# Ten of twelve chunks of each half's modulation map moved from TensorE to VectorE dot products

## The chip, the core and the metric

The program runs on one NeuronCore of a Trainium2 chip. The metric is the device time of one launch in microseconds, as the median of the runs; lower is better.

## What is computed

Four layers act on 512 latent and 128 context tokens of width 1024. Each layer has a token mixer (attention, pooling, Fourier, attention) and a gated feed-forward part, and both are modulated by six vectors per layer and per stream. These come from a small linear map of the conditioning vector, and this change is about that map:

```python
def ada_mods(cond, w, b):                        # w: 1024 x 6144 per layer
    mod = (jax.nn.silu(cond) @ w + b)[:, None, :]
    return jnp.split(mod, 6, axis=-1)            # sh1, sc1, g1, sh2, sc2, g2

for i in range(DEPTH):
    sh1, sc1, g1, sh2, sc2, g2 = ada_mods(cond, ada_w[i], ada_b[i])
    h = modulate(rmsnorm(x, norm_mix[i]), sh1, sc1)
    x = x + g1 * mixer(h)
    h = modulate(rmsnorm(x, norm_ffn[i]), sh2, sc2)
    x = x + g2 * conv_ffn(h, ffn_w_in[i], ffn_conv_w[i], ffn_conv_b[i], ffn_w_out[i])
```

conv_ffn multiplies h by w_in (1024 x 5632), convolves each column with three taps along the tokens, gates one half with SiLU of the other, and multiplies by w_out (2816 x 1024). There are two conditioning vectors, c for the latent tokens and c_ctx for the context tokens, so the map is a product with two rows only: per layer 24 MB of weights and hardly any arithmetic.

## The kernel before, in words

**Layout.** Features lie on the 128 partitions and the 642 token columns along the free axis, so x is 8 tiles of 128 x 642. Each product is made in units. A unit is one 128-column block of a weight matrix against all tokens: it runs over k tiles (8 for the up-projection, 11 for a half of the down-projection), with five matmuls in each k tile (lines 515 to 519), because every fp32 operand is split into a high and a low part. ScalarE makes the high part w_hi of a unit's weights (line 896), VectorE the low part w_lo (line 1200). Both have two buffers, as have w_raw and the PSUM banks. So unit u+2 can start only when VectorE has done two things for unit u: taken it out of PSUM (`taken`) and made w_lo of unit u+2 (`lo_made`).

**The feed-forward part.** It comes in two halves of the hidden width for each layer. A half is 22 up-projection units (11 pairs of gate and value) and then 8 down-projection units. For every up unit VectorE, in `up_step`, rescales the result out of PSUM (lines 1341, 1334, 1343), makes w_lo of unit u+2, waits for ScalarE to pad and to apply the middle tap (lines 1139, 1144), and adds the two outer taps (lines 1566, 1568). After the second unit of a pair it also makes the gated product and its split f (lines 1574, 1580, 1581). ScalarE applies the SiLU (line 1150) after the first unit of the pair and ahead of the second unit's tail copy (line 901). In the down-projection VectorE's `update` adds the unit to x (line 1363, with line 1334 for the tail) and makes w_lo. The last k tiles of the first down unit need the last f. Each engine runs its instructions in the written order.

**The modulation map.** The weights of the next layer's map are computed during this layer's feed-forward part, 12 chunks of 256 columns in each half (`NCH` = 24 for a layer). A chunk is one DMA of 1 MB into one of two `ada_w` buffers and one `ada_multiply` (line 629): 16 short matmuls on TensorE between two units, which gather in a PSUM bank. A chunk follows units 1, 3, 5 and so on, and two stand behind unit 21. At the end of the half `ada_copy`, `ada_turn` (line 639) and `ada_add` bring the rows onto the partitions and add the bias. The last layer has no next one, so its two halves carry no chunk. The first layer's own map is computed at the start and during its attention.

**DMA.** All transfers are issued from SyncE's queue, in written order; each waits for the buffer that it fills.

**Attention.** VectorE adds the mask and takes the row maximum with one instruction that has an accumulator output (line 1475), for 40 work items of a layer. Of the five token blocks the fourth, `nb` 3, worked on 512 columns, of which 384 hold keys.

Of the kernel before, what the change touches and what calls it, by code (L numbers as in the profile page):

```python
# [57 lines left out]
FIRST_PAIRS = FIRST_CHUNKS // 2  # L58
COND_COLS = 62
# [33 lines left out]
def build(nc, t):  # L93
    with ExitStack() as ctx:
# [14 lines left out]
        ada_rows = sb("ada_rows", [P, AW])  # L109
        cond_act = sb("cond_act", [P, KT, COND_COLS])  # L110
# [17 lines left out]
        tail_low = [sb(f"tail_low{s}", [P, TAIL]) for s in range(2)]  # L128
# [31 lines left out]
        with ExitStack() as a:  # L160
# [6 lines left out]
            band = sb("band", [P, 512], F32, a)  # L167
# [71 lines left out]
        cond_in = sem("cond_in")  # L239
        ada_mm = sem("ada_mm")  # L240
# [111 lines left out]
        def _(sp):  # L352
# [16 lines left out]

            def chunk_rows(c):  # L370
                return t["ada_w"][c].rearrange("p (k c) -> p k c", k=KT)
# [17 lines left out]
            sp.dma_start(conv[:], t["conv"]).then_inc(conv_in, 16)  # L389
            sp.wait_ge(ada_mm, FIRST_CHUNKS)  # L390

            for layer, kind in enumerate(KINDS):
# [30 lines left out]
                for half in range(2):  # L423
# [6 lines left out]
                    c0 = NCH * (layer + 1) + half * NCH // 2  # L430

                    with sp.Fori(0, HALF // 2) as i:
                        for n in range(4):
                            load_unit(i * 4 + (ub + n), n % 2, KT, looped(t["w_in"], KT, i * 4 + (up_row + n)))
                            if n % 2 and layer + 1 < DEPTH:
                                if kind == "pool":
                                    sp.wait_ge(pool_done, KT)
                                c = i * 2 + (c0 + n // 2)
                                load_chunk(c, n // 2, looped(t["ada_w"], KT, c))
                    load_units(ub + 2 * HALF - 2, 2)  # L440
                    if layer + 1 < DEPTH:
                        for c in range(c0 + HALF - 1, c0 + HALF + 1):
                            load_chunk(c, c % 2, chunk_rows(c))

                    with sp.Fori(0, KT // 2) as i:
                        for n in range(2):
                            load_unit(i * 2 + (ub + 2 * HALF + n), n, HALF,
                                      looped(t["w_out"], HALF, i * 2 + ((2 * layer + half) * KT + n)))
                    if half and layer + 1 < DEPTH and KINDS[layer + 1] == "pool":

                        sp.wait_ge(ada_mm, NCH * (layer + 2))
# [9 lines left out]
        def _(pool):  # L461
# [7 lines left out]
            for s in range(2):  # L469
                pool.memset(u_pad[s][:], 0.0).then_inc(setup_done, 1)  # L470
# [1269 lines left out]
```

## Time and profile before

| what | value |
|---|---|
| median of three runs | 2802.01 us (2801.58 to 2804.84) |
| profiled execution: its own time | 2805.35 us |
| profiled execution: span | 2803.6 us, mean granted TensorE clock 0.984 |
| TensorE busy | 2705.3 us, 96% |
| VectorE busy | 1691.4 us, 60% |
| ScalarE busy | 1259.5 us, 45% |
| HBM read | 274.87 MB, 99 GB/s over the span |

The span runs from the first to the last instruction; the profiled execution's time is 1.75 us longer than it. Busy shares are averages over the whole span, and only say which engine to look at. What an edit is worth is read from the stage in which it lies.

### The profile page before, as it was taken

How to read it: one execution, taken by the hardware profiler on the slowest of the kernel's cores; microseconds unless marked ns; L12 is line 12 of the kernel's file. 1: busy time of each engine (PE TensorE's matmuls, PEld its weight loads, DVE VectorE, ACT ScalarE, POOL GpSimd, SP SyncE). 2: the span in 40 equal slices, each digit the busy share in tenths (PEclk: the TensorE clock that was granted, in tenths of full speed). 3: DMA queues.
4: the chain of work that ended last, by engine and by line, in shares of the span. 5: the costliest groups of instructions: out<-in, count | busy, mean ns of one | idle time of the engine just before them, and what ended most of it. 6: DMA issues, size and time to landing. Idle time of an engine off the chain costs nothing.

```text
span 2803.6 us, 45744 instructions
## 1 busy us (share of the span) xinstructions
PE 2705.3 (96%) x17088; PEld 2448.3 (87%) x17088; DVE 1691.4 (60%) x3134; ACT 1259.5 (45%) x2205; POOL 123.9 (4%) x146
## 2 busy tenths in 40 slices
PE   6989999999998999999899999999998999999999
PEld 5966898998998899989879889998997789999999
DVE  3788467547736773565433775477467947754772
ACT  3478355324425552343323553244245935532441
POOL 1000100000011000000101000000100010000000
PEclk9999999999999999999899999999999999999999
DMA  6233244233421442343202433343221012222222
GB/s 262 60 110 121 84 150 143 93 126 129 139 72 68 135 149 92 137 137 120 75 1 68 137 134 110 108 143 136 67 83 43 2 46 61 75 87 63 70 84 79
DMA packets 62466, 280.35 MB, mean 100 GB/s; under 512 B 7392, under 2 KB 9568, under 8 KB 49632
## 3 DMA queue, kind: packets, MB, share of 16 engines
q1 hardware_dynamic: 62304, 278.05, 29.3%
q8 instruction: 119, 1.95, 0.3%
q14 instruction: 43, 0.35, 0.0%
HBM read 274.87 MB, written 3.15 MB: 99 GB/s over the span
## 4 chain that ended last, share of the span: by engine, by line
PE 80%; DVE 11%; ACT 4%; issue 3%; DMA 1%; DVEq 0%; SPq 0%; ACTq 0%; POOL 0%
PE ps L517 17%; PE ps L515 14%; PE ps L516 13%; PE ps L518 13%; PE ps L519 9%; PE ps L629 3%; PE ps L732 2%; PE ps L718 2%; PE ps L831 2%; ACT conv_out L1144 1%; DVE conv_out L1568 1%; DVE conv_out L1566 1%; PE ps L703 1%; PE ps L576 1%; DVE prob L1475 1%
## 5 line engine op out<-in xcount | busy, mean ns | idle before, releaser
L517 PE MATMUL ps<-h,w_hi 128*128 128x512 f32 x1768 | 701.2, 397 | 0.0
L515 PE MATMUL ps<-h,w_hi 128*128 128x386 f32 x1768 | 612.9, 347 | 11.5 <-DVE h L1271 4.9
L516 PE MATMUL ps<-h,w_hi 128*128 128x386 f32 x1768 | 603.5, 341 | 0.0
L518 PE MATMUL ps<-h,w_lo 128*128 128x386 f32 x1768 | 599.5, 339 | 0.0
L901 ACT ACTIVATE tail_low<-ps 128x256 f32<-128x256 f32 x281 | 107.3, 382 | 926.5 <-PE ps L519 926.5
L519 PE MATMUL ps<-h,w_lo 128*128 128x256 f32 x1768 | 503.7, 285 | 0.0
L519 PEld LDWEIGHTS ps<-h,w_lo 128*128 128x128 f32 x1768 | 334.1, 189 | 79.8
L1200 DVE TENSOR_TENSOR w_lo<-w_raw,w_hi 128x1024 fp32r<-128x1024 f32 (+1 forms) x288 | 377.8, 1312 | 31.4 <-ACT w_hi L896 26.8
L515 PEld LDWEIGHTS ps<-h,w_hi 128*128 128x128 f32 x1768 | 339.6, 192 | 42.1 <-issue 28.6
L896 ACT ACTIVATE w_hi<-w_raw 128x1024 fp32r<-128x1024 f32 (+1 forms) x288 | 323.5, 1123 | 42.1 <-DVE x L1363 21.6
L1363 DVE SCALAR_TENSOR_TENSOR x<-ps,mods,x 128x385 f32<-128x385 f32 (+2 forms) x102 | 58.1, 581 | 462.6 <-PE ps L519 440.3
L516 PEld LDWEIGHTS ps<-h,w_hi 128*128 128x128 f32 x1768 | 336.6, 190 | 0.0
L517 PEld LDWEIGHTS ps<-h,w_hi 128*128 128x128 f32 x1768 | 334.8, 189 | 0.0
L518 PEld LDWEIGHTS ps<-h,w_lo 128*128 128x128 f32 x1768 | 334.2, 189 | 0.0
L1566 DVE SCALAR_TENSOR_TENSOR conv_out<-u_pad,conv,conv_out 128x642 f32<-128x642 f32 x176 | 156.4, 889 | 208.8 <-ACT conv_out L1144 208.8
L517 PE MATMUL ps<-f,w_hi 128*128 128x512 f32 x660 | 260.5, 395 | 0.0
L1139 ACT ACTIVATE u_pad<-scaled 128x512 f32<-128x512 f32 x352 | 178.9, 557 | 143.1 <-DVE scaled L1343 135.6
L515 PE MATMUL ps<-f,w_hi 128*128 128x386 f32 x660 | 225.0, 341 | 4.1 <-DVE f L1581 3.2
L516 PE MATMUL ps<-f,w_hi 128*128 128x386 f32 x660 | 224.5, 340 | 0.0
L518 PE MATMUL ps<-f,w_lo 128*128 128x386 f32 x660 | 222.2, 337 | 0.0
L1341 DVE TENSOR_TENSOR scaled<-ps,rstd 128x386 f32<-128x386 f32 x200 | 111.7, 558 | 136.4 <-PE ps L519 135.1
L519 PE MATMUL ps<-f,w_lo 128*128 128x256 f32 x660 | 186.5, 283 | 0.0
(149 smaller groups left out, 3677.5 us busy)
## 6 DMA issues: line engine op xcount, KB each, us to landing
ada_w<-in_ada_w SPq DMA_DIRECT2D x90, 1024.0 KB, 5.6
w_raw<-in_w_in SPq DMA_DIRECT2D x176, 512.0 KB, 3.6
w_raw<-in_w_out SPq DMA_DIRECT2D x64, 704.0 KB, 4.1
w_raw<-in_w_qkv SPq DMA_DIRECT2D x24, 512.0 KB, 3.6
w_raw<-in_w_o SPq DMA_DIRECT2D x16, 512.0 KB, 3.6
first_w<-in_ada_w SPq DMA_DIRECT2D x6, 1024.0 KB, 14.6
w_raw<-in_w_fnet SPq DMA_DIRECT2D x8, 512.0 KB, 3.6
x<-in_x SPq DMA_DIRECT2D x1, 2568.0 KB, 10.4
```

The source lines that it names most:

```text
L515: pe.matmul(main, wh, b[:, 0, 0:MAIN], start=first, stop=False)
L516: pe.matmul(main, wh, b[:, 1, 0:MAIN], start=False, stop=False)
L517: pe.matmul(wide, wh, b[:, :, MAIN:NT], start=first, stop=last, skip_group_check=True)
L518: pe.matmul(main, wl, b[:, 0, 0:MAIN], start=False, stop=last)
L519: return pe.matmul(wide[:, 0:TAIL], wl, b[:, 0, MAIN:NT], start=False, stop=last, skip_group_check=True)
L629: mm = pe.matmul(out[0][32 * j:32 * j + 32, :], cond_act[:, 4 * r + j, bass.ds(b * 2, ROW_COLS)], weights[:, 4 * r + j, :], start=(first a ...
L896: act.activation(w_hi[par][:, 0:k, :], w_raw[par][:, 0:k, :], ACT.Copy).then_inc(hi_made, 1)
L901: act.activation(tail_low[par][:], ps[:, 2 * par + 1, TAIL:2 * TAIL], ACT.Copy).then_inc(tail_copied, 1)
L1139: op = act.activation(u_pad[par][:, at + 1:at + 1 + n], scaled[par][:, at:at + n], ACT.Identity, bias=scaled[par][:, SHIFT_AT[cnd]:SHIFT_A ...
L1200: dve.tensor_tensor(w_lo[par][:, 0:k, :], w_raw[par][:, 0:k, :], w_hi[par][:, 0:k, :].bitcast(F32), ALU.subtract).then_inc(lo_made, 1)
L1341: dve.tensor_tensor(scaled[par][:, 0:MAIN], ps[:, 2 * par, 0:MAIN], rstd[:, 0:MAIN], ALU.mult)
L1566: own.link(dve.scalar_tensor_tensor(conv_out[par][:], u_pad[par][:, 0:NT], cw(0), conv_out[par][:], ALU.mult, ALU.add))
```

## The change

For each half, TensorE keeps 2 of the 12 chunks. The other 10 chunks (20 tiles of 128 outputs) become dot products on VectorE. The host passes the weights transposed (`ada_t`), so that one output column of the map lies on one partition, and the two conditioning vectors repeated on all partitions (`cond_wide`, 1 MB, loaded once, SiLU applied once by ScalarE). A tile of 128 outputs then takes two instructions over 1024 elements, one for each conditioning vector, that multiply and sum into an accumulator output, and one small addition of the bias. The product itself is thrown away: the first goes into PSUM banks 4 and 5, the second over its own input.

Eight tiles of a half are done in the up-projection (`up_dots`), one after the first unit of each of the first six pairs and of pairs 6 and 8, with a buffer `row_w` of their own. Six pairs of tiles are done in the down-projection (`down_dots`), after each of the first six updates, in the two `ada_w` buffers. The loops over the up units are cut into one of three and one of two turns.

Apart from that the tail of a unit is copied into the buffer in which it is then added (`tail_low` is gone), and in the attention `nb` 3 now works on 384 columns with a wider `band` table.

```diff
+PE_CHUNKS = 2
+UP_ROWS = 8
+DOWN_PAIRS = (NCH - CT * PE_CHUNKS - UP_ROWS) // 2
...
+            def load_up_row(k, layer, half):
+                sp.wait_ge(row_used, k + (rows_in(layer, half) + 1))
+                sp.dma_start(row_w[:], row_of(k, layer, half)).then_inc(row_in, 16)
+
+            def load_down_rows(j, layer, half):
+                sp.wait_ge(row_used, rows_in(layer, half) + UP_ROWS + max(j - 1, 0) + 1)
...
                         for n in range(2, 2 * HALF):
                             unit(ub + n, n % 2, KT, h_tiles, None, (ub + n) // 2)
-                            if n % 2 and n < 2 * HALF - 1:
+                            if n % 2 and n // 2 < PE_CHUNKS:
                                 b = n // 2
                                 ada_multiply(batch, b, b % 2, chunk_turn(c0 + b))
-                        ada_multiply(batch, HALF - 1, (HALF - 1) % 2, chunk_turn(c0 + HALF - 1))
-                        ada_multiply(batch, HALF, HALF % 2, chunk_turn(c0 + HALF))
...
+            def up_dots(k, layer, half):
+                r = k + rows_in(layer, half)
+                tile = k + (24 * half + CT * PE_CHUNKS)
+                dve.wait_ge(wide_made, 1)
+                dve.wait_ge(row_in, k * 16 + (UP_ROWS * (2 * layer + half) * 16 + 16))
+                dve.wait_ge(row_put, r + 1)
+                ada_dots(row_w[:], 0).then_inc(row_used, 1)
+                dve.wait_ge(row_used, r + 2)
...
+                dve.tensor_tensor(dst, dots[:, 0, :], bias, ALU.add).then_inc(row_put, 1)
+
+            def down_dots(j, par, turn, layer, half):
...
+                op = ada_dots(down_row(par)[:, 0, :], 0)
+                op.then_inc(pair_half, 1)
+                dve.wait_ge(pair_half, j + (DOWN_PAIRS * (2 * layer + half) + 1))
+                ada_dots(down_row(par)[:, 1, :], 1).then_inc(row_used, 1)
+                dve.wait_ge(row_used, r + 2)
...
+            def ada_dots(row, n):
+                dve.tensor_tensor_reduce(
+                    out=ps[:, INV_LAT:INV_CTX + 1, :].rearrange("p b n -> p (b n)"), in0=row,
+                    in1=cond_wide[:, 0, :], scale=1.0, scalar=0.0, op0=ALU.mult, op1=ALU.add,
+                    accum_out=dots[:, n, 0:1])
+                return dve.tensor_tensor_reduce(
+                    out=row, in0=row, in1=cond_wide[:, 1, :], scale=1.0, scalar=0.0,
+                    op0=ALU.mult, op1=ALU.add, accum_out=dots[:, n, 1:2])
...
-                    with dve.Fori(0, HALF // 2) as i:
-                        own.enter(i, 6)
-                        for n in range(4):
-                            up_step(i * 4 + (ub + n), n % 2, i * 4 + (v0 + n), i * 2 + (v0 + n) // 2,
-                                    i * 2 + n // 2, KT)
-                    own.leave(HALF // 2)
+                    for at, turns, every in ((0, 3, 2), (12, 2, 4)):
+                        with dve.Fori(0, turns) as i:
+                            own.enter(i, 6)
+                            for n in range(4):
+                                up_step(i * 4 + (ub + at + n), n % 2, i * 4 + (v0 + at + n),
+                                        i * 2 + (v0 + at + n) // 2, i * 2 + (at + n) // 2, KT)
+                                if n % every == 0 and not last:
+                                    up_dots(i * (4 // every) + ((6 if at else 0) + n // 2), layer, half)
+                        own.leave(turns)
...
                             update(i * 2 + (ud + 2 + n), n, i * 2 + (2 + n), gate)
                             split_lo(i * 2 + (ud + 4 + n), n, HALF)
+                            if not last:
+                                down_dots(i * 2 + (2 + n), n, i + 1, layer, half)
...
-        KEYS = ((128, 384), (0, 384), (0, 384), (0, 256), (128, 256))
-        BLOCKS = ((1, 2, 3), (0, 1, 2, 3), (0, 1, 2, 3), (0, 1, 3), (1,))
+        KEYS = ((128, 384), (0, 384), (0, 384), (128, 384), (128, 256))
+        SPAN = ((128, 512), (0, 512), (0, 512), (0, 384), (128, 256))
+        BLOCKS = ((1, 2, 3), (0, 1, 2, 3), (0, 1, 2, 3), (0, 1, 2), (1,))
```

On VectorE, in the up-projection loop, these are the rows from the outer taps of a pair's first unit to the rescaling of its second unit, before the change (ISA and REGISTER_ALU are instructions of the sequencer, for addresses and wait values):

```order
L1566 SCALAR_TENSOR_TENSOR conv_out<-u_pad,conv,conv_out 128x642
L83 ISA
L1568 ISA
L1568 SCALAR_TENSOR_TENSOR conv_out<-u_pad,conv,conv_out 128x642
L1340 REGISTER_ALU
L1341 TENSOR_TENSOR scaled<-ps,rstd 128x386
```

At the same place of the changed kernel, where line numbers are its own (ISA with names is the multiply-and-sum instruction, the one with `dots` alone reads its accumulator out):

```order
L1676 SCALAR_TENSOR_TENSOR conv_out<-u_pad,conv,conv_out 128x642
L1295 ISA
L1296 REGISTER_ALU
L1323 ISA ps,dots<-row_w,cond_wide 128x1024
L1323 ISA dots 128x1
L1327 ISA row_w,dots<-row_w,cond_wide 128x1024
L1327 ISA dots 128x1
L1298 REGISTER_ALU
L1304 ISA
L1304 REGISTER_ALU
L1304 TENSOR_TENSOR mods<-dots,ada_bias 128x2
L1450 REGISTER_ALU
```

The dot products stand between the second outer tap of unit u and the rescaling of unit u+1, so everything that VectorE does for the pair's second unit comes behind them.

On VectorE, in the down-projection loop, these are the rows of one update before the change, up to the next one:

```order
L1363 SCALAR_TENSOR_TENSOR x<-ps,mods,x 128x385
L1334 TENSOR_TENSOR tail<-ps,tail_low 128x256
L1363 ISA
L1363 SCALAR_TENSOR_TENSOR x<-tail,mods,x 128x127
L1363 ISA
L1363 SCALAR_TENSOR_TENSOR x<-tail,mods,x 128x128
L1199 REGISTER_ALU
L1200 TENSOR_TENSOR w_lo<-w_raw,w_hi 128x1408
L1348 REGISTER_ALU
```

In the changed kernel, from w_lo on:

```order
L1267 TENSOR_TENSOR w_lo<-w_raw,w_hi 128x1408
L1310 ISA
L1311 REGISTER_ALU
L1323 ISA ps,dots<-ada_w,cond_wide 128x1024
L1323 ISA dots 128x1
L1327 ISA ada_w,dots<-ada_w,cond_wide 128x1024
L1327 ISA dots 128x1
L1314 REGISTER_ALU
L1323 ISA ps,dots<-ada_w,cond_wide 128x1024
L1323 ISA dots 128x1
L1327 ISA ada_w,dots<-ada_w,cond_wide 128x1024
L1327 ISA dots 128x1
```

Here four multiply-and-sum instructions stand behind w_lo, so they come after what TensorE waits for from this unit, and ahead of the next update.

## Rows read from the trace of the kernel before

**Rows 1.** The page, part 1: busy us, share, instructions.
```profile
PE 2705.3 (96%) x17088; PEld 2448.3 (87%) x17088; DVE 1691.4 (60%) x3134; ACT 1259.5 (45%) x2205; POOL 123.9 (4%) x146
```

**Rows 2.** Windows: stretch, length, busy PE, PEld, DVE, ACT, POOL, clock, DMA, GB/s.
```profile
357.10:521.05 163.95, 163.95 (x1044) 147.54 (x1043) 118.75 (x166) 90.28 (x128) 0.00 (x0) 1.00 0.41 140
...
600.61:768.34 167.73, 167.73 (x1065) 151.18 (x1064) 119.50 (x166) 80.63 (x121) 0.00 (x0) 1.00 0.41 141
...
2335.57:2494.70 159.13, 155.69 (x869) 145.25 (x867) 117.75 (x165) 89.21 (x128) 0.00 (x0) 1.00 0.26 78
2494.70:2570.89 76.19, 76.14 (x432) 72.31 (x433) 24.18 (x41) 12.59 (x17) 0.00 (x0) 1.00 0.21 66
```

**Rows 3.** Timeline of VectorE, layer 0, second half: one pair of units.
```profile
646.51 0.56 DVE L1341 TENSOR_TENSOR scaled<-ps,rstd 128x386 f32<-128x386 f32 x1
...
650.41 0.89 DVE L1566 SCALAR_TENSOR_TENSOR conv_out<-u_pad,conv,conv_out 128x642 f32<-128x642 f32 x1 [1.31 <-ACT conv_out L1144]
651.44 0.89 DVE L1568 SCALAR_TENSOR_TENSOR conv_out<-u_pad,conv,conv_out 128x642 f32<-128x642 f32 x1
653.56 0.56 DVE L1341 TENSOR_TENSOR scaled<-ps,rstd 128x386 f32<-128x386 f32 x1 [1.23 <-PE ps L519]
...
661.81 0.56 DVE L1341 TENSOR_TENSOR scaled<-ps,rstd 128x386 f32<-128x386 f32 x1
```

**Rows 4.** Timeline of TensorE: the turning of rows, and a chunk.
```profile
525.00 0.53 PE L639 MATMUL ps<-pick,ada_rows 128*128 128x32 f32 x4
...
653.46 1.07 PE L629 MATMUL ps<-ada_w,cond_act 128*32 128x256 f32 x16
```

**Rows 5.** Timeline of VectorE, last layer, first half (no chunks).
```profile
2350.20 0.55 DVE L1341 TENSOR_TENSOR scaled<-ps,rstd 128x386 f32<-128x386 f32 x1
...
2356.99 0.43 DVE L1334 TENSOR_TENSOR tail<-ps,tail_low 128x256 f32<-128x256 f32 x1 [0.61 <-ACT tail_low L901]
...
2364.84 0.56 DVE L1341 TENSOR_TENSOR scaled<-ps,rstd 128x386 f32<-128x386 f32 x1
...
2481.15 0.55 DVE L1341 TENSOR_TENSOR scaled<-ps,rstd 128x386 f32<-128x386 f32 x1
...
2493.87 0.83 DVE L1581 TENSOR_TENSOR f<-prod,f 128x642 fp32r<-128x642 f32 x1
```

**Rows 6.** Groups of VectorE by form: busy us, mean ns, idle before.
```profile
L1200 DVE TENSOR_TENSOR w_lo<-w_raw,w_hi 128x1024 fp32r<-128x1024 f32 x224 | 273.9, 1223 | 4.9 <-ACT w_hi L896 1.6
...
L1475 DVE CUSTOM_DVE_ANT_0 prob<-ps,band 128x512 f32<-128x512 f32 x96 | 65.6, 683 | 13.5 <-PE ps L706 13.5
...
L1580 DVE TENSOR_SCALAR f<-prod 128x642 f32 x80 | 39.8, 497 | 13.1 <-DVE prod L1574 7.3
...
L1475 DVE CUSTOM_DVE_ANT_0 prob<-ps,band 128x384 f32<-128x384 f32 x32 | 17.6, 550 | 3.9 <-PE ps L706 3.9
```

**Rows 7.** Timeline of VectorE in the attention: one masked maximum.
```profile
234.13 0.69 DVE L1475 CUSTOM_DVE_ANT_0 prob<-ps,band 128x512 f32<-128x512 f32 x1 [1.05 <-PE ps L706]
...
234.75 0.08 DVE L1475 DVE_READ_ACCUMULATOR2_ANT stat<- 128x1 f32 x1
...
234.87 0.27 DVE L1482 TENSOR_SCALAR stat<-stat,neg_scale,neg_sink 128x1 f32<-128x1 f32 x1
```

**Rows 8.** Timeline of VectorE in a down-projection: two updates.
```profile
2525.28 0.62 DVE L1363 SCALAR_TENSOR_TENSOR x<-ps,mods,x 128x385 f32 x1 [6.43 <-PE ps L519]
...
2534.98 0.62 DVE L1363 SCALAR_TENSOR_TENSOR x<-ps,mods,x 128x385 f32 x1 [6.45 <-PE ps L519]
```

**Rows 9.** The page, part 6: DMA issues, median us to landing.
```profile
ada_w<-in_ada_w SPq DMA_DIRECT2D x90, 1024.0 KB, 5.6
```

**Rows 10.** Windows in the first attention, columns as in rows 2.
```profile
147.00:175.00 28.00, 20.85 (x206) 15.10 (x208) 23.13 (x85) 19.29 (x51) 1.69 (x8) 0.82 0.28 89
...
232.00:261.00 29.00, 26.32 (x308) 19.10 (x306) 24.52 (x83) 24.63 (x59) 1.35 (x7) 1.00 0.52 177
```

More of the change, by code:

```diff
@@ L109, in build @@
         ada_rows = sb("ada_rows", [P, AW])
+        cond_wide = sb("cond_wide", [P, 2, D])
+        row_w = sb("row_w", [P, D])
+        dots = sb("dots", [P, 2, 2])
         cond_act = sb("cond_act", [P, KT, COND_COLS])
@@ L436, in _ @@
                                 if kind == "pool":
                                     sp.wait_ge(pool_done, KT)
-                                c = i * 2 + (c0 + n // 2)
-                                load_chunk(c, n // 2, looped(t["ada_w"], KT, c))
-                    load_units(ub + 2 * HALF - 2, 2)
[L441 to L448, printed above, removed]
+                                load_chunk(q0 + n // 2, n // 2, chunk_rows(c0 + n // 2))
@@ new lines, in _ @@
+                        with sp.Fori(0, 2) as i:
+                            for n in range(4):
+                                load_up(i, 4, n)
+                                if n % 2:
+                                    load_up_row(i * 2 + (2 + n // 2), layer, half)
+                        with sp.Fori(0, 2) as i:
+                            for n in range(4):
+                                load_up(i, 12, n)
+                                if n == 1:
+                                    load_up_row(i + 6, layer, half)
+                    else:
+                        with sp.Fori(0, HALF // 2) as i:
+                            for n in range(4):
+                                load_up(i, 0, n)
@@ L449, in _ @@
+                    load_units(ub + 2 * HALF - 2, 2)
+                    if more:
+                        sp.wait_ge(ada_mm, q0 + PE_CHUNKS)
+                    for n in range(KT):
+                        load_units(ub + 2 * HALF + n, 1)
+                        if more and 2 <= n < 2 + DOWN_PAIRS:
+                            load_down_rows(n - 2, layer, half)
                     if half and layer + 1 < DEPTH and KINDS[layer + 1] == "pool":
-                        sp.wait_ge(ada_mm, NCH * (layer + 2))
+                        sp.wait_ge(ada_mm, chunks_in(layer + 1, 0))
+                        sp.wait_ge(row_used, rows_in(layer + 1, 0) + 1)
@@ L705, in scores @@
                             if nb < 4:
[L706 removed]
+                                mm = pe.matmul(out[:, CACHED[nb]:CACHED[nb] + P], q, ck[rows, ga, :],
+                                               start=True, stop=True)
                             mm.then_inc(s_done, 1)
@@ new lines, in down_dots @@
+            def down_dots(j, par, turn, layer, half):
+                r = j + (rows_in(layer, half) + UP_ROWS)
+                tile = j * 2 + (24 * half + CT * PE_CHUNKS + UP_ROWS)
+                dve.wait_ge(down_row_in[par], turn * 16 + (DOWN_PAIRS // 2 * (2 * layer + half) * 16 + 16))
+                dve.wait_ge(row_put, r + 1)
+                op = ada_dots(down_row(par)[:, 0, :], 0)
[3 more added lines that the diff above has]
+                dve.wait_ge(row_used, r + 2)
+                tiles = slice(tile, tile + 2) if isinstance(tile, int) else bass.ds(tile, 2)
+                dve.tensor_tensor(mods[(layer + 1) % 2][:, tiles, :], dots[:], ada_bias[:, layer + 1, tiles, :],
+                                  ALU.add).then_inc(row_put, 1)
```

90 lines of the change are left out of this document (65 added, 25 removed).

## The prediction

> **What bounds the kernel now.** The first view is the page: TensorE is busy 96% of the span and VectorE 60% [rows 1]. That invites the thought that VectorE has room for 40% more. The windows by stage say how a half of the feed-forward part is paced. TensorE is busy without a gap in the up-projections that carry chunks, and VectorE is busy 118.75 of 163.95 us there [rows 2]. Busy time is not occupied time, though, so the third view is VectorE's timeline of one pair of units. Its pair takes 15.30 us, from 646.51 to 661.81, and the only wait for TensorE in it is 1.23 us. The odd unit's work ends exactly where the next unit's begins [rows 3]. The rest of VectorE's idle time lies inside its own chain: it waits 1.31 us for ScalarE between making w_lo and the outer taps [rows 3], and nothing in its order can fill that. So VectorE occupies 15.30 - 1.23 = 14.07 us of a pair. TensorE needs 7.05 us for a unit (646.51 to 653.56), so 14.10 us for a pair, and the chunk between them makes the other 1.20 us (15.30 - 14.10), which agrees with its row of 1.07 us [rows 3, 4].
>
> The last layer shows what is left when the chunks go. There a pair takes VectorE 14.64 us (2350.20 to 2364.84), longer than 14.07, since it now runs late and waits 0.61 us for ScalarE, whose tail copy stands behind the SiLU [rows 5]. TensorE is busy only 155.69 of 159.13 us: VectorE already sets the pace by a little [rows 2]. VectorE is therefore the engine to which work can be added in an up-projection only at full price.
>
> **What the change removes.** Ten chunks a half, 60 in all, at 1.20 us: 72 us of TensorE. In the up-projection this is worth only what lies between the pace before and that of the last layer. Two chunks stay, 2.4 us a half, and lie under the wait for VectorE.
>
> **What a dot product costs.** No row has a multiply-and-sum over 1024 elements with both inputs in SBUF. The nearest is the masked maximum, also a custom instruction with an accumulator output: 683 ns for 512 elements and 550 for 384, thus 1.04 ns an element and 0.683 + 512 x 0.00104 = 1.215 us for 1024. A subtraction of two SBUF tensors of 1024 takes 1.223 us, the same [rows 6]. The readout starts 0.62 us into a 0.69 us instruction and takes 0.08 [rows 7], so each of the two occupies about 1.24 us. Behind them comes a wait for their own end (0.04 us in rows 7, and I add 0.1 for the registers in a loop) and a small addition, which I take at 0.12 net of its overlap with the next instruction. Together D = 2.48 + 0.04 + 0.10 + 0.12 = 2.74, and I use 2.7 us for a tile in the up-projection. Bounds: 2.43, if nothing but the two instructions counts, and 3.3, if each of the three joints costs 0.2 more.
>
> **The up-projection after.** Of the 11 pairs, 8 carry a dot product, 2 do not, and the last is the short one behind the loop, 2481.15 to 2494.70 or 13.55 us [rows 5]. In a pair with dots, ScalarE finishes SiLU, tail copy and w_hi while VectorE is at the dots, so I use 14.07 and not 14.64 for it. From the first rescaling to the last f that is
>
> 8 x 14.07 + 2 x 14.64 + 13.55 + 8 x 2.7 = 177.0 us.
>
> TensorE needs 21 x 7.05 + 2.4 + 10 of the 11 k tiles of the first down unit (8.8) = 159.3 us for the same stretch, so it waits for w_lo and `taken` in nearly every unit, and once more for the last f.
>
> **The down-projection after.** A unit takes 9.70 us, and VectorE waits 6.45 of it, so it occupies 3.25 us [rows 8]. Four multiply-and-sum instructions and the joints add 4 x 1.24 + 0.4 = 5.4: 8.65 us, which fits. They stand behind w_lo, so TensorE doesn't wait for them. If that cover were gone (over 6.45 us of dots) each of six units would cost the difference. The stretch then lasts as in the last layer, 76.19 us [rows 2], plus 0.53 for turning the rows [rows 4]: 76.7.
>
> **The sum.** A first half lasts 163.95 us and 79.56 more (521.05 to 600.61) = 243.5 now, and 177.0 + 76.7 = 253.7 after: +10.2. A second half starts without VectorE being late: 167.73 + 79.56 = 247.3 now and 253.7 after: +6.4 [rows 2]. Three layers: 3 x (10.2 + 6.4) = +49.9 us. A microsecond of D is worth 48.
>
> **The other edits.** In the attention 8 of 40 items of two layers shrink from 512 to 384 columns: 0.133 us for each of two maxima [rows 6], 4.3 us in all, and the scaling, ScalarE's exponential and its copy shrink with them. VectorE and ScalarE are each busy about 24.5 of 29 us there [rows 10], so either may pace it. I take -5 us, bounds 0 and -7. The rest I cost at nothing. The 1 MB load of `cond_wide` lies behind the first weights and ahead of a wait. Its SiLU lies where ScalarE waits for the first rescaling. The tail's shared buffer is free whenever the unit is done. A row is ordered when the previous dots end, a pair ahead of its use, about 14 us, against 5.6 us for a 1 MB load, twice its size [rows 9]. If rows came later than that, all weight loads behind them on SyncE's queue would be late too.
>
> The profiled execution took 2805.35 us, 3.3 above the median. The change is carried over to the median: 2802.0 + 49.9 - 5 = **2847 us**.
>
> **The rivals.** *The multiply-and-sum runs at half rate.* The two inputs of the masked maximum come from PSUM and SBUF, here both come from SBUF. At 2.08 ns an element an instruction takes 0.15 + 2.13 = 2.28 us, D is 4.9 and the up-projection grows by another 17 us a half. In the down-projection the unit needs 3.25 + 9.5 = 12.8 us against 9.70, and with six such units and two to recover in I work out 12 us. That gives 2847 + 6 x 29 = 3020 us. For it speaks that no row has this form; against it that the plain subtraction with two SBUF inputs runs at full rate [rows 6]. The Trainium skill, on the page Vector Engine (DVE) Microarchitecture Reference, section Points that are easy to get wrong, says of a related instruction shape that two SBUF sources that aren't bf16 halve the throughput, because no read port is left for the accumulator. Whether that holds for this custom instruction no row shows.
>
> *The multiply-and-sum runs at two elements a cycle*, as line 1580 does (642 elements in 497 ns) [rows 6]. It then takes 0.68 us, D is 1.7, and the sum is 49.9 - 48 - 5 = -3: 2799 us. This is where the sign turns, at D about 1.7. Line 1580 has one tensor input; no instruction with two in the rows does that.
>
> *The dots fill waits, so TensorE stays the bound.* If ScalarE, being ahead by the length of the dots, took the 1.3 us out of each unit's chain [rows 3], a pair would need 14.07 + 2.7 - 2.6 = 14.2 us, TensorE would pace the half at about 236 us, and the result would be 3 x (243.5 + 247.3 - 2 x 236) = 56 us less, and 5 for the attention: 2741 us. Against it: in the last layer ScalarE is also ahead, and the pair got longer there, not shorter [rows 5]. What fixes that wait is that padding and middle tap must follow the rescaling.
>
> *The clock falls.* With pairs of 14.07 + 2.7 = 16.8 us TensorE would be busy 84%. At 91% busy the granted clock stayed 1.00, at 74% it was 0.82 [rows 10]. A unit at 0.82 takes 8.6 us against 8.4 available: some 3 us a half, 2867 us. The Trainium skill, on TensorE: Matmul & The Clock Gate, tells of a kernel whose short idle times between matmul groups made the clock swing; the last layer's short waits left it at 1.00 in every window of rows 2, which speaks against it here.
>
> **Chances and range.** My forecast, D between 2.43 and 3.3: 0.78. Clock: 0.03. Half rate: 0.07. Two elements a cycle: 0.04, half of it within 0.2%. Waits filled: 0.05. The remaining 0.03 is that several small terms cancel to no change. D alone spans 2834 to 2876, the attention adds 5 up and 2 down, and I add 5 below and nothing above for pairs whose length I took from other stages: 2825 to 2881. With the clock's case inside it holds about 0.81. Slower by over 0.2% (which is about what a measurement of this kernel can tell from no change): 0.88. Within: 0.05. Faster: 0.07.
>
> **What the profile after would show.** Right: multiply-and-sum rows of about 1.22 us; VectorE's rescaling never waiting for TensorE in the up-projections of the first three layers; pairs of 16.8 us for the first six and 14.6 without dots; TensorE idle some 18 us a half, named after w_lo and f; down units still 9.70 us apart; granted clock 1.00. Wrong: rows of 2.3 us, or of 0.7; pairs of 14.1 to 14.3 with dots in them, which would mean that I misread the chain; or down units further apart than 9.7.

## The result: slower by 1.9%, and the profile after

The changed kernel takes 2858.01 us (median of four runs, 2855.48 to 2862.28) against 2803.43 us for the kernel before on the same chip (four runs, 2801.58 to 2807.28). The ratio is 1.0194, with a 95% interval from 1.0176 to 1.0213. The forecast was 2847 us in a range of 2825 to 2881: +44.9 us was expected, and +54.6 us came.

The page of the changed kernel, part 1, stands beside [rows 1]:

```profile
PE 2659.0 (93%) x16128; PEld 2419.7 (85%) x16128; DVE 1980.3 (69%) x3698; ACT 1235.2 (43%) x2197; POOL 125.2 (4%) x146
```

TensorE lost 46.3 us of work and VectorE gained 288.9 us, yet the span grew by 51.0 us (2803.6 to 2854.6). The windows of the first two up-projections and of the last layer's first, in the columns of [rows 2], show where:

```profile
355.57:530.51 174.94, 159.89 (x901) 146.14 (x899) 135.94 (x206) 77.64 (x119) 0.00 (x0) 1.00 0.31 106
608.91:784.67 175.76, 162.83 (x922) 149.67 (x920) 136.06 (x206) 79.12 (x121) 0.00 (x0) 1.00 0.30 106
2386.56:2545.52 158.96, 155.72 (x869) 145.28 (x867) 117.63 (x165) 89.17 (x128) 0.00 (x0) 1.00 0.24 78
```

TensorE was busy without a gap in the first two [rows 2]. Now it is idle for 15.05 and 12.93 us of them, at a granted clock of 1.00. The waits of TensorE in the whole span (what was waited for, us in total, times, longest) name VectorE's w_lo (the second row, for GpSimd's sum of squares, is answered by e7):

```profile
PE ps L581 <- DVE w_lo L1267: 82.8, 92, 3.7
...
PE ps L642 <- POOL sq_sum L546: 12.9, 3, 8.5
PE ps L581 <- DVE f L1689: 12.4, 8, 1.6
```

VectorE's timeline of one pair with dot products, layer 0, second half, is the counterpart of [rows 3] (line 1451 is the rescaling, 1674 and 1676 are the outer taps, 1304 is the addition of the bias):

```profile
658.98 0.55 DVE L1451 TENSOR_TENSOR scaled<-ps,rstd 128x386 f32<-128x386 f32 x1
...
662.85 0.89 DVE L1674 SCALAR_TENSOR_TENSOR conv_out<-u_pad,conv,conv_out 128x642 f32<-128x642 f32 x1 [1.40 <-ACT conv_out L1211]
663.88 0.89 DVE L1676 SCALAR_TENSOR_TENSOR conv_out<-u_pad,conv,conv_out 128x642 f32<-128x642 f32 x1
664.69 1.23 DVE L1323 CUSTOM_DVE_ANT_0 ps<-row_w,cond_wide 128x1024 f32<-128x1024 f32 x1
...
667.32 0.16 DVE L1304 TENSOR_TENSOR mods<-dots,ada_bias 128x2 f32 x1 [0.26 <-DVE dots L1327]
667.40 0.55 DVE L1451 TENSOR_TENSOR scaled<-ps,rstd 128x386 f32<-128x386 f32 x1
...
675.54 0.55 DVE L1451 TENSOR_TENSOR scaled<-ps,rstd 128x386 f32<-128x386 f32 x1
```

From the first dot to the next rescaling 2.71 us pass, and the pair takes 16.56 us. The wait for TensorE is gone, and the wait for ScalarE ahead of the outer taps is no shorter than it was (1.40 us, before 1.31). The window of this one pair shows TensorE busy 14.64 of 16.56 us, and the granted clock still 1.00:

```profile
658.98:675.54 16.56, 14.64 (x82) 13.40 (x81) 12.87 (x21) 7.17 (x11) 0.00 (x0) 1.00 0.27 95
```

The multiply-and-sum instructions, grouped by form (count, busy us, mean ns), had no counterpart before:

```profile
L1323 DVE CUSTOM_DVE_ANT_0 ps<-ada_w,cond_wide 128x1024 f32<-128x1024 f32 x72 | 109.1, 1516 | 1.2
...
L1327 DVE CUSTOM_DVE_ANT_0 ada_w<-ada_w,cond_wide 128x1024 f32<-128x1024 f32 x72 | 87.8, 1219 | 0.0
L1323 DVE CUSTOM_DVE_ANT_0 ps<-row_w,cond_wide 128x1024 f32<-128x1024 f32 x48 | 58.9, 1226 | 0.0
L1327 DVE CUSTOM_DVE_ANT_0 row_w<-row_w,cond_wide 128x1024 f32<-128x1024 f32 x48 | 58.6, 1220 | 0.0
```

One group is out of line: the first dot of a tile in the down-projection has a mean of 1516 ns. A mean above its siblings is a hint that a few of its instructions are far longer, so the next view is the timeline. In the trace 15 of the 72 are long (2.59 to 2.61 us), five in each second half, and none in a first half. In a first half VectorE's updates stay one unit of TensorE apart:

```profile
563.18 0.62 DVE L1473 SCALAR_TENSOR_TENSOR x<-ps,mods,x 128x385 f32 x1 [1.32 <-PE ps L585]
...
564.81 1.62 DVE L1267 TENSOR_TENSOR w_lo<-w_raw,w_hi 128x1408 fp32r<-128x1408 f32 x1
566.35 1.23 DVE L1323 CUSTOM_DVE_ANT_0 ps<-ada_w,cond_wide 128x1024 f32<-128x1024 f32 x1
...
572.91 0.62 DVE L1473 SCALAR_TENSOR_TENSOR x<-ps,mods,x 128x385 f32 x1 [1.36 <-PE ps L585]
```

That is 9.73 us from update to update, with a remaining wait for TensorE of 1.36. In the second half of the same layer it is otherwise:

```profile
806.08 0.62 DVE L1473 SCALAR_TENSOR_TENSOR x<-ps,mods,x 128x385 f32 x1 [0.39 <-PE ps L585]
...
809.47 1.62 DVE L1267 TENSOR_TENSOR w_lo<-w_raw,w_hi 128x1408 fp32r<-128x1408 f32 x1 [1.67 <-ACT w_hi L962]
811.01 2.61 DVE L1323 CUSTOM_DVE_ANT_0 ps<-ada_w,cond_wide 128x1024 f32<-128x1024 f32 x1
...
817.80 0.62 DVE L1473 SCALAR_TENSOR_TENSOR x<-ps,mods,x 128x385 f32 x1 [0.19 <-issue]
```

Here 11.72 us pass, and the wait for TensorE is gone. Two things in the chain are not there in a first half: VectorE waits 1.67 us for ScalarE's w_hi, and the first dot takes 2.61 us where its sibling takes 1.23. The timelines of ScalarE and of GpSimd at the same place show what both are doing:

```profile
808.05 1.38 ACT L962 ACTIVATE w_hi<-w_raw 128x1408 fp32r<-128x1408 f32 x1 [1.84 <-DVE x L1473]
809.34 0.73 ACT L1247 ACTIVATE sq<-x 128x642 f32 x1
...
810.15 2.39 POOL L546 TENSOR_TENSOR sq_sum<-sq_sum,sq 128x642 f32<-128x642 f32 x1 [9.30 <-ACT sq L1247]
```

Only in a layer's second half do the updates finish x, so only there ScalarE squares it for the next norm and GpSimd adds the squares up.

**Where the 51.0 us of the span lie.** The stretches are cut at the first rescaling and at the last f of each half, as [rows 2] are; the last attention begins at the next first rescaling behind layer 2:

| stretch | before | after | difference | forecast |
|---|---|---|---|---|
| six up-projections with dots | 995.0 | 1053.5 | +58.4 | +67.0 |
| three first-half down-projections | 238.7 | 232.1 | -6.6 | -8.6 |
| behind the second half of layers 0 and 1, to the next up-projection | 375.0 | 376.0 | +1.0 | -5.7 |
| second down-projection of layer 2 | 84.9 | 91.8 | +6.9 | -2.9 |
| rest (start, last attention, last layer) | | | -8.8 | -5 |

The sum is +51.0 us against a forecast of +44.8. The rest is -1.5 us at the start, -7.3 in the last attention and 0.0 in the last layer. The 3.6 us between +51.0 in the profiled execution and +54.6 in the medians lie within the spread of runs (6.8 us from fastest to slowest).

### The profile page after: what moved, and what is told of

It reads as the page before. It is cut to its first block, busy times and chain, and to the rows that moved or that the text cites. A ratio compares the mean times of both kernels' runs of the same rounds, so it can differ in the third digit from the quotient of the medians.

```text
span 2854.6 us, 44413 instructions
## 1 busy us (share of the span) xinstructions
PE 2659.0 (93%) x16128; PEld 2419.7 (85%) x16128; DVE 1980.3 (69%) x3698; ACT 1235.2 (43%) x2197; POOL 125.2 (4%) x146
## 4 chain that ended last, share of the span: by engine, by line
PE 38%; DVE 34%; ACT 13%; issue 11%; DVEq 2%; ACTq 1%; DMA 1%; POOL 0%; SPq 0%
PE ps L583 7%; ACT conv_out L1211 6%; PE ps L581 6%; DVE conv_out L1674 6%; PE ps L582 5%; PE ps L584 5%; DVE conv_out L1676 4%; PE ps L585 4%; DVE ps L1323 3%; ACT u_pad L1206 3%; DVE prod L1682 3%; DVE scaled L1451 3%; DVE scaled L1453 2%; ACT w_hi L962 2%; DVE tail L1444 2%
## 5 line engine op out<-in xcount | busy, mean ns | idle before, releaser
L967 ACT ACTIVATE tail<-ps 128x256 f32<-128x256 f32 x281 | 105.2, 374 | 639.0 <-PE ps L585 638.9
L581 PE MATMUL ps<-f,w_hi 128*128 128x386 f32 x660 | 226.0, 342 | 16.4 <-DVE f L1689 12.4
L546 POOL TENSOR_TENSOR sq_sum<-sq_sum,sq 128x642 f32<-128x642 f32 x56 | 105.4, 1883 | 1818.5 <-ACT sq L998 1704.8
```

What stands on the lines that cost most here:

```text
L546: pool.tensor_tensor(sq_sum[:], sq_sum[:], sq[kk % 2][:], ALU.add).then_inc(sq_added, 1)
L581: pe.matmul(main, wh, b[:, 0, 0:MAIN], start=first, stop=False)
```

## Experiments

Theory A in the expectations is the forecast's account: dots placed behind VectorE's chain lengthen the up-projection by their whole length, because VectorE sets its pace. Its rivals put the loss elsewhere, as each expectation says. What the profile after shows of the second halves' down-projections and of the end of layer 0 is tested from e5 on. All kernels compute the whole map.

The kernel before was run beside each group: its medians were 2803.4 us with the changed kernel, 2804.6 with e1 to e4, 2804.5 with e5 to e8 and 2804.6 with e9; e1 to e4, e5 to e8 and e9 ran on three different chips. A difference between two groups, as "less than the changed kernel", therefore carries about 1 us of doubt beside its spread; the ratios are to the kernel before in the same group.

The diffs show each edit's main lines. One more edit goes with e1 to e4, e8 and e9: SyncE's order of loads is written out unit by unit, and with the split dots (e3, e8, e9) each row is loaded one unit later. In e2 this rewritten order left the up-projections at 175.0 to 176.4 us, so it isn't what shortens them elsewhere.

**e1: dots in the down-projection only.** Six chunks stay on TensorE, and no row is done in the up-projection.

```diff
-PE_CHUNKS = 2
-UP_ROWS = 8
+PE_CHUNKS = 6
+UP_ROWS = 0
```

> The changed kernel with 6 chunks a half on TensorE and no dot products in the up-projection; the six pairs of tiles in the down-projection stay. Theory A (the loss comes from dots placed in VectorE's chain of the up-projection): up-projections return to TensorE's pace with fewer chunks, about 160 us a half against 175 in the changed kernel, so about 2760 us, faster than both. Theory B (the loss comes from the down-projections, where VectorE and GpSimd block each other, and from what follows them): the loss stays, about 2855 us.

Measured: 2778.33 us (2775.55 to 2780.66), ratio 0.9905, interval 0.9888 to 0.9921. With six chunks fewer and the other edits (e4) in it, this part of the change is a gain, so the net loss is in the up-projection. It is 18 us short of Theory A's number. Most of that is the number's own term of 160 us: the six up-projections took 160.4 to 164.4 us, 974.6 in all against 960. Second halves' down-projections still cost something: the stretch from the last f to the next layer's up-projection is 132.60 us behind layer 0, where 129.53 stood before.

**e2: dots in the up-projection only.** Eight chunks stay on TensorE, and `down_dots` is left out.

```diff
-PE_CHUNKS = 2
+PE_CHUNKS = 8
```

> The changed kernel with 8 chunks a half on TensorE, the eight dot products in the up-projection, and none in the down-projection. Theory A: the up-projections stay at about 175 us, since the extra chunks lie under TensorE's wait, and only the second halves' down-projections recover (updates 9.7 us apart instead of 11.7, some 16 us in all), so about 2840 us. Theory B: about 2800 us, as before the change.

Measured: 2840.08 us (2834.80 to 2844.45), ratio 1.0134, interval 1.0117 to 1.0151. The six up-projections take 175.0 to 176.4 us, as in the changed kernel, though TensorE has six chunks more to do. TensorE's work is no longer what they cost.

**e3: the same dots, in the wait for ScalarE.** The two instructions of a tile are parted: one stands behind w_lo of the pair's first unit, one behind w_lo of its second, ahead of the 1.3 us wait for the middle tap. The bias is added behind the pair.

```diff
                     split_lo(u + 2, par, k_next)
+                    if fill is not None:
+                        fill()
                     dve.wait_ge(conv_init, v + 1)
```

> The changed kernel with the same work on every engine, but the two instructions of an up-projection tile placed in two successive units, each behind w_lo, where VectorE waits 1.3 us for ScalarE; the small addition stands behind the pair. Theory A (place in the chain decides): pairs fall from 16.5 to about 14.6 us, the up-projections from 175 to about 160 us, and the kernel takes about 2765 us, faster than before the change. Rival C (VectorE's amount of work decides, wherever it stands): about 2858 us.

Measured: 2770.26 us (2768.86 to 2771.58), ratio 0.9881, interval 0.9864 to 0.9897. Theory A gave 2765. The six up-projections take 159.4 to 161.9 us instead of 174.9 to 176.4, which is 89.2 us in all, and the time fell by 87.8 against the changed kernel. Where a dot stands decides the sign of the change, and the rival that VectorE's amount of work decides (2858 us) is out. VectorE's timeline of this kernel (line 1263 is w_lo, 1329 the dot, 1688 the first outer tap, 1463 and 1456 the second unit's rescaling and tail):

```profile
652.66 1.22 DVE L1263 TENSOR_TENSOR w_lo<-w_raw,w_hi 128x1024 fp32r<-128x1024 f32 x1
653.80 1.23 DVE L1329 CUSTOM_DVE_ANT_0 ps<-row_w,cond_wide 128x1024 f32<-128x1024 f32 x1
...
655.30 0.89 DVE L1688 SCALAR_TENSOR_TENSOR conv_out<-u_pad,conv,conv_out 128x642 f32<-128x642 f32 x1 [0.21 <-ACT conv_out L1207]
...
657.13 0.55 DVE L1463 TENSOR_TENSOR scaled<-ps,rstd 128x386 f32<-128x386 f32 x1
658.30 0.42 DVE L1456 TENSOR_TENSOR tail<-ps,tail 128x256 f32<-128x256 f32 x1 [0.61 <-ACT tail L963]
```

The dot of 1.23 us has taken the place of a wait of 1.40, of which 0.21 is left. The next wait is the one of [rows 5], 0.61 us for ScalarE's tail copy, and with it a pair takes 14.6 us.

**e4: no dots at all.** All twelve chunks are on TensorE, `up_dots` and `down_dots` are left out; the wide conditioning table, the shared tail buffer and the shorter attention blocks stay.

```diff
-PE_CHUNKS = 2
-UP_ROWS = 8
+PE_CHUNKS = 12
+UP_ROWS = 0
```

> The other edits alone: all 12 chunks of a half on TensorE as before, no dot products; the load of the conditioning rows and its SiLU, the shared tail buffer and the narrower fourth block of the attention stay. Both theories expect the sum of the stages outside the feed-forward parts: the traces give about 9 us less than before, 2795 us. My recorded term was 5 us less, 2798 us. If the load or the SiLU costs something, it shows here as a time above 2800 us.

Measured: 2796.96 us (2793.79 to 2803.82), ratio 0.9975, interval 0.9965 to 0.9985. The other edits are worth 7.6 us. Moving the ten chunks of a half to dot products therefore cost 2858.0 - 2797.0 = 61.0 us (62.2 when each is set against the kernel before in its own group).

**e5: w_hi ahead of the waits.** In the second half's down-projection ScalarE waited for the update and for GpSimd's last addition before it made w_hi, only because the squares stood behind them. It now makes w_hi first.

```diff
+                                split_hi(i * 2 + (ud + n + 4), n, HALF, i + (ud + 4) // 2)
                                 act.wait_ge(taken[n], i + (ud + 2) // 2 + 1)
                                 act.wait_ge(sq_added, i * 2 + ((KT - 1) * 2 * (layer + 1) + n))
-                                split_hi(i * 2 + (ud + n + 4), n, HALF, i + (ud + 4) // 2)
```

> The changed kernel; in the second halves' down-projection ScalarE makes the high part of the next weights ahead of its wait for the update and for GpSimd, not behind it. If VectorE's 1.6 us wait for w_hi is a part of the 11.7 us between updates there, they fall to about 10.1 us and the three stretches behind the last f lose about 10 us in all: 2848 us. If the multiply-and-sum beside GpSimd is alone to blame, the distance stays 11.7 us and the time 2858 us.

Measured: 2841.75 us (2840.47 to 2843.33), ratio 1.0135, interval 1.0118 to 1.0152; 16.3 us less than the changed kernel, where some 10 were expected. The third to sixth updates of second halves are 9.95 to 10.37 us apart. The first dot still meets GpSimd, as the view of the tile `ada_w` shows (min, median and max in ns):

```profile
L1323 DVE CUSTOM_DVE_ANT_0 ps<-ada_w,cond_wide x72: 1222/1232/2608, 535.7 to 2065.4; 128x1024 f32<-128x1024 f32 x72
```

**e6: only one input in SBUF.** The first conditioning vector is copied into PSUM at the start of a half's down-projection, and the first dot of each tile reads it there. Its product, which went to PSUM, goes to SBUF. The second dot of a tile keeps both inputs in SBUF.

```diff
-                op = ada_dots(down_row(par)[:, 0, :], 0)
+                op = down_pair(down_row(par)[:, 0, :], 0)
...
+            def down_pair(row, n):
+
+                dve.tensor_tensor_reduce(
+                    out=row_w[:], in0=ps[:, INV_LAT:INV_CTX + 1, :].rearrange("p b n -> p (b n)"), in1=row,
+                    scale=1.0, scalar=0.0, op0=ALU.mult, op1=ALU.add, accum_out=dots[:, n, 0:1])
...
+                    if not last:
+                        own.link(dve.tensor_copy(ps[:, INV_LAT:INV_CTX + 1, :].rearrange("p b n -> p (b n)"),
+                                                 cond_wide[:, 0, :]))
```

> The changed kernel; in the down-projections the first vector is copied into the two free PSUM banks once a half (a copy of 1024 elements, about 1.2 us where VectorE waits for a unit), and the first multiply-and-sum of each tile reads it there, so that it has one SBUF input, and writes its product to SBUF. If the 2.60 us of the instruction that meets GpSimd's addition come from two SBUF inputs beside GpSimd, it falls to 1.23 us and updates are 10.3 us apart: about 2850 us. If the meeting itself or the engine's order makes it long, it stays 2.60 us and 2858 us.

Measured: 2852.19 us (2847.43 to 2853.21), ratio 1.0167, interval 1.0150 to 1.0184; 5.8 us less than the changed kernel. The two sets of runs do not overlap, but their spreads are as large and the intervals of the two ratios overlap. The profile tells more. The third to sixth updates of second halves are 10.6 to 11.1 us apart. The long instances are gone, though GpSimd's addition still runs beside the dot; the view of the same tile in this kernel:

```profile
L1323 DVE CUSTOM_DVE_ANT_0 row_w<-ps,ada_w x72: 1210/1222/1225, 538.1 to 2072.9; 128x1024 f32<-128x1024 f32 x72
L1326 DVE CUSTOM_DVE_ANT_0 ada_w<-ada_w,cond_wide x72: 1215/1220/1465, 539.3 to 2074.1; 128x1024 f32<-128x1024 f32 x72
```

The second row of this view settles the cause. The timelines of GpSimd and VectorE at one such place:

```profile
811.53 2.38 POOL L546 TENSOR_TENSOR sq_sum<-sq_sum,sq 128x642 f32<-128x642 f32 x1 [9.29 <-ACT sq L1247]
...
812.41 1.22 DVE L1323 CUSTOM_DVE_ANT_0 row_w<-ps,ada_w 128x1024 f32<-128x1024 f32 x1
...
813.55 1.45 DVE L1326 CUSTOM_DVE_ANT_0 ada_w<-ada_w,cond_wide 128x1024 f32<-128x1024 f32 x1
```

The dot with one input in SBUF runs through GpSimd's addition at its usual length. The next one, with two, begins 0.36 us before that addition ends and is longer by 0.24. It ends 1.09 us behind the addition, as the long dot of the changed kernel does (1.08). Both of these dots write to SBUF, so it is the inputs and not the output that decide. What e6 takes out of a unit is thus 1.38 - 0.24 = 1.14 us, which is the step from 11.70 to 10.56.

**e7: the next layer's weights ahead of the last rows.** At the end of layer 0 SyncE's queue waited for the last dots, to load the pooling mixer's 1 MB of weights into their buffer, and only then loaded layer 1's first w_raw. That w_raw now goes first.

```diff
+                        load_units(UNIT0[layer + 1], 2)
                         sp.wait_ge(ada_mm, chunks_in(layer + 1, 0))
```

At their old place these two loads are left out.

> The changed kernel; at the end of layer 0 SyncE orders the first two weight blocks of layer 1 ahead of its wait for the last dot product and ahead of the 1 MB of pooling weights, not behind them. If ScalarE's 13 us wait for those weights is what delays the squares and GpSimd's sums there, TensorE's wait for the sums falls from 8.5 to about 4 us and the kernel takes 5 us less, 2853 us. If GpSimd's late sums come from the late updates alone, nothing changes: 2858 us.

In the changed kernel the order had cost this (VectorE's update and next w_lo, then ScalarE's w_hi, which waited for the transfer):

```profile
853.03 0.62 DVE L1473 SCALAR_TENSOR_TENSOR x<-ps,mods,x 128x385 f32<-128x385 f32 x1
...
859.85 1.23 DVE L1267 TENSOR_TENSOR w_lo<-w_raw,w_hi 128x1024 fp32r<-128x1024 f32 x1 [5.22 <-ACT w_hi L962]
...
858.76 1.06 ACT L962 ACTIVATE w_hi<-w_raw 128x1024 fp32r<-128x1024 f32 x1 [13.04 <-DMA w_raw<-in_w_in]
```

Measured: 2855.24 us (2851.79 to 2857.46), ratio 1.0181, interval 1.0164 to 1.0198. The medians of the two kernels differ by 2.8 us, which is less than the spread of either, so the time doesn't show the gain of 5 that was expected. The profile is clearer: behind layer 0 the stretch to the next up-projection fell from 132.83 to 128.26 us, and TensorE's longest wait for the sum of squares from 8.5 to 3.8 us:

```profile
PE ps L644 <- POOL sq_sum L548: 9.6, 3, 3.8
```

**e8: the four edits together.**

> The dots in the waits of the up-projection together with the three edits of the down-projection and of the order of loads. If the causes are separate, their gains add up: 2770 us with the dots in the waits alone, less 12 to 18 us, about 2755 us. If VectorE's amount of work takes over as the bound, about 2770 us.

Measured: 2751.52 us (2747.77 to 2755.27), ratio 0.9809, interval 0.9792 to 0.9826. The single edits sum to 87.8 + 16.3 + 5.8 + 2.8 = 112.7 us, and together they give 106.5. The updates of a second half are back at TensorE's pace (9.72 us), as VectorE's timeline in layer 2 shows, with one update between the two rows:

```profile
1954.46 0.62 DVE L1496 SCALAR_TENSOR_TENSOR x<-ps,mods,x 128x385 f32 x1 [1.10 <-PE ps L583]
...
1973.91 0.62 DVE L1496 SCALAR_TENSOR_TENSOR x<-ps,mods,x 128x385 f32 x1 [1.10 <-PE ps L583]
```

The stretch behind layer 1 took 247.16 us in this profile, against 243.16 in the changed kernel: the granted clock was 0.86 in its last 25 us, where it was 1.00 there in the changed kernel. Part of the 6 us missing from the sum may lie there; one profile doesn't show how often it happens.

**e9: SiLU behind the tail copy, on top of e8.** ScalarE applied the gate's SiLU ahead of the second unit's tail copy, so VectorE waited 0.61 us for that tail once it was the late engine.

```diff
                     tail_copy(u, par)
+                    if par == 1:
+                        act.wait_ge(conv_done, v + 2)
+                        act.activation(gate_act[:], conv_out[0][:], ACT.Silu).then_inc(silu_made, 1)
                     split_hi(u + 2, par, k_next, half_u + 1)
...
-                    if par == 0:
-                        act.wait_ge(conv_done, v + 3)
-                        act.activation(gate_act[:], conv_out[0][:], ACT.Silu).then_inc(silu_made, 1)
```

> All four edits of the previous run, and ScalarE's SiLU of the gate moved from ahead of the odd unit's tail copy to behind it. Theory P (after the gap edit the tail wait of 0.61 us in the odd unit is what keeps VectorE's pair at 14.6 us): the wait goes, a pair takes 14.1 us, TensorE's 2 x 7.05, and the six up-projections lose up to 11 x 0.5 = 5.5 us each; the last layer's two as well: 2751.5 - 8 x 5 = about 2712 us, 2730 if only half of it comes. Theory Q (the pair is held by VectorE's own instructions and the 1.3 us wait, and ScalarE, now with SiLU ahead of w_hi, is late for w_lo instead): pairs stay at 14.6 us or grow, 2750 to 2765 us, with a new wait named w_lo behind w_hi.

Measured: 2724.67 us (2714.11 to 2727.01), ratio 0.9707, interval 0.9683 to 0.9731. It is the fastest version, 26.9 us below e8 and 79.96 us below the kernel before. Its windows of layer 0's up-projections and of the last layer's first (columns as in [rows 2]) show why it isn't 2712:

```profile
360.22:515.31 155.09, 155.09 (x899) 145.82 (x898) 135.32 (x206) 77.92 (x119) 0.00 (x0) 1.00 0.35 113
592.31:751.48 159.17, 159.17 (x922) 149.55 (x920) 135.70 (x206) 79.33 (x121) 0.00 (x0) 1.00 0.34 111
2265.67:2419.15 153.48, 153.17 (x869) 145.14 (x867) 116.58 (x165) 89.31 (x128) 0.00 (x0) 1.00 0.26 81
```

TensorE has no gap left with the dots in place, so in these windows the rest of the 5.5 us a half isn't to be had from VectorE. From e8 to e9 the six up-projections fell by 19.5 us and the last layer's two by 8.7. VectorE's timeline of one pair in it, 14.14 us from 402.80 to 416.94, shows that the tail (line 1467) no longer waits, and that the new wait is 0.50 us for w_hi, behind the SiLU:

```profile
408.43 0.56 DVE L1474 TENSOR_TENSOR scaled<-ps,rstd 128x386 f32<-128x386 f32 x1
408.90 0.42 DVE L1467 TENSOR_TENSOR tail<-ps,tail 128x256 f32<-128x256 f32 x1
...
410.28 1.23 DVE L1265 TENSOR_TENSOR w_lo<-w_raw,w_hi 128x1024 fp32r<-128x1024 f32 x1 [0.50 <-ACT w_hi L960]
```

Theory Q foresaw that wait, but not that it would be shorter than what it replaces. Theory P was right on the pair.

## Why the prediction was right, and where it was not

**The bound was read rightly.** VectorE occupied 14.07 of 15.30 us of a pair, and anything added there was paid in full. e2 shows it from one side (six more chunks on TensorE cost the up-projections nothing), e3 from the other (the same instructions in a wait of the chain cost almost nothing: pairs of 14.6 us with them, 14.5 without). e3 also refutes two sentences of the prediction: that nothing in VectorE's order can fill the wait of 1.31 us, and that work can be added to VectorE in an up-projection only at full price.

**The dot's price was right.** Each instruction takes 1.22 to 1.23 us, as worked out from the masked maximum, and D is 2.71 us against 2.7. The up-projection still came out at 175.6 us in the mean and not at 177.0. The error lies in the base: 16.56 - 2.71 = 13.85 us, not 14.07. An instruction in these rows starts up to 0.1 us before the row ahead of it has ended. From 651.44 to 653.56 [rows 3] 2.12 us pass, and where nothing holds VectorE it is 0.81 (663.88 to 664.69 above); the wait for TensorE was thus 1.31 and not the printed 1.23. That is 0.08 of the 0.22; another 0.11 lies in the pair's second unit, which took 8.25 us before and 8.14 now, and 0.03 ahead of the second outer tap (4.93 and 4.90). A pair without dots took 14.5 us, not 14.64: the one in [rows 5] is the longest of its half. The term was too large by 8.6 us over the six halves.

**First halves came as forecast, in part by luck.** Up- and down-projection together were 253.34, 252.39 and 253.21 us against 253.7. The up-projections were 1.4 us shorter in the mean than forecast, the down-projections 0.7 longer (77.4 against 76.7).

**The step that failed is "8.65 us, which fits".** It holds in first halves (9.73 us, 1.36 left) and fails in second ones. The prediction itself named down units further apart than 9.7 us as a sign of being wrong. I took the update of [rows 8], from the last layer's first half, for all halves. In second halves there are two more users of the same time. ScalarE makes w_hi only after the update: the 1.60 us that VectorE waited for it were already there in the kernel before, hidden behind VectorE's spare time. And GpSimd adds squares there. Before the change its addition took longer the more of w_lo was still to run, which I had not looked at; the timelines of VectorE and GpSimd in the kernel before:

```profile
825.03 1.63 DVE L1200 TENSOR_TENSOR w_lo<-w_raw,w_hi 128x1408 fp32r<-128x1408 f32 x1 [1.60 <-ACT w_hi L896]
...
825.71 2.39 POOL L480 TENSOR_TENSOR sq_sum<-sq_sum,sq 128x642 f32<-128x642 f32 x1 [7.26 <-ACT sq L1180]
833.61 1.72 POOL L480 TENSOR_TENSOR sq_sum<-sq_sum,sq 128x642 f32<-128x642 f32 x1 [5.52 <-ACT sq L932]
```

The first addition ends 1.44 us behind the end of w_lo (826.66), and so does the second, whose w_lo ended at 833.89.

So a unit took 8.65 + 1.67 + 1.38 = 11.70 us, which is what the updates show. e5 removes the first of the two, e6 all but 0.24 us of the second, and with both the pace is TensorE's again (e8). The Trainium skill, on SBUF — State Buffer, section Who interferes with whom, says that a VectorE instruction with both inputs in SBUF contends with a GpSimd instruction that reads SBUF; it calls the shared ports an exclusive lock and says that the order of issue decides who blocks. The rows agree: GpSimd's addition runs from 810.15 to 812.54, the dot that begins at 811.01 ends at 813.62, which is 1.08 us after that, and with one input in PSUM it is never late (e6).

**"The rows and their transfers cost nothing" was half right.** Rows came in time (`row_w` 3.6 us in the median from issue to landing, `ada_w` 5.0, and no wait of VectorE in the trace is for a transfer). But the two `ada_w` buffers are now released by dots at the very end of the half, and SyncE waited for that with the next layer's weights queued behind: 4.6 us behind layer 0 (e7, in one profile of each kernel). At the end of layer 2 the next norm's gain needs the last dots, and its chain sits ahead of the seventh update. That update came 72.75 us behind the last f where it had been 64.35. Of these 8.4 us, 3.4 had gathered by the sixth update; from the sixth to the seventh 15.98 us pass, where it was 10.99. I didn't try that alone.

**The second halves' loss did not reach the end everywhere.** Behind layer 1 the updates are just as far apart, yet the stretch to the next up-projection became 2.3 us shorter. Its seventh update comes late, but the eighth stands only 3.59 us behind it, where it was 9.75: the last updates carry no dots, so VectorE has caught up there. The last update comes 71.90 us after the last f, before 72.57. What gives the time back in the Fourier layer I did not separate.

**The other edits** were worth 7.6 us (e4), just beyond the 0 to 7 taken, where I used 5.

**How near the number came is partly luck.** In the table the up-projections and the rest came out 12.4 us better than forecast, and everything behind the last f of a half 18.5 us worse. The two largest errors, 8.6 us on the up-projections and some 16.5 on the second halves' down-projections and what follows them, have opposite signs.

**The rivals.** Half rate (3020 us) is refuted by 1.22 us an instruction, two elements a cycle (2799 us) by the same number, and the falling clock (2867 us) by 1.00 in the up-projections' windows, and in that of a single pair with dots, where TensorE was busy 88% and not 84%. "The dots fill waits" (2741 us) was wrong for this change, and right as a mechanism: the wait of 1.3 us ends with ScalarE, so ScalarE being ahead doesn't shorten it, but an instruction placed inside it is nearly free (e3).

## What to carry to other kernels

An engine that is busy 60% of the span, and 72% of a stage, can already be the bound there, if its waits lie inside its own chain. Such waits are the cheapest place for added work: cut it into pieces as long as the wait and put them there, not behind the chain. When work is added to a repeated stage, look at that stage in every kind of turn (here first and second halves), at every engine that works only in some of them, and at the waits that spare time had covered until then.

## What the runs showed of the hardware

- A multiply-and-sum over 128x1024 elements with both inputs in SBUF took 1.22 us, and 2.61 us when GpSimd's addition of two SBUF tensors had begun 0.86 us ahead of it. With one input in PSUM its maximum over 72 instances was 1.23 us beside the same additions. A dot with two inputs in SBUF ended 1.08 us behind the end of such an addition whether it had begun 1.53 us ahead of that end (the changed kernel) or 0.36 (e6, 1.09 us).
- The contention goes both ways. GpSimd's 128x642 addition took 2.39 us when 0.95 us of VectorE's w_lo (two inputs in SBUF) were left at its start, 1.93 with 0.50 left (e5), 1.72 with 0.28 left, and 1.55 in the pooling mixer, where no w_lo ran beside it. In the first three cases it ended 1.43 or 1.44 us behind w_lo.
- TensorE kept a granted clock of 1.00 in up-projections where it waited 0.8 to 1.15 us at each unit of most pairs with dots (busy 14.64 of 16.56 us).
